# Four transitions and both routings reordered in a two-layer attention, Fourier and mixture-of-experts forward pass

## The chip, the core and the metric

The kernel runs on one core of a Trainium2 chip. The metric is the device time of one execution in microseconds (us). The engines are named as the profile names them: PE is the matrix engine (PEld its weight loads), DVE the vector engine, ACT the scalar engine, POOL the engine that issues indirect DMAs here, and SP the queue that issues most weight loads.

## What is computed

The reference runs DEPTH = 2 layers over 256 context tokens and 256 latent tokens of width 1024. Cut to what matters:

```python
for i in range(DEPTH):
    last = i == DEPTH - 1
    h_l = modulate(rmsnorm(x, g_norm1[i]), sh1, sc1)      # latents; h_c likewise for the context
    out_l, out_c = token_mixer(h_l, h_c, ...)             # differential attention, Fourier mixing, gates
    x = x + ga1 * out_l
    h2_l = modulate(rmsnorm(x, g_norm2[i]), sh2, sc2)
    y = moe(tokens of h2, ...)                            # 512 tokens in layer 0, 256 latents in layer 1
    x = x + ga2 * y_latents                               # and ctx = ctx + cga2 * y_context in layer 0
return rmsnorm(x, g_final)

def moe(h, w_router, b_router, w_e_gate, w_e_up, w_e_down):
    aff = sigmoid(h @ w_router); sel = aff + b_router
    # best group of 4 experts by its top-2 sum, then the top 2 experts in it
    w_top = w_top / sum(w_top)                            # the token's shares
    for e in range(16):
        he = silu(h @ w_e_gate[e]) * (h @ w_e_up[e])
        y = y + gates[:, e:e + 1] * (he @ w_e_down[e])
```

## The kernel before

Each engine runs its own program, written out by hand in order, and the programs meet at semaphores; nothing reorders an engine's queue. Weights stream from memory in chunks of 512 KB (two blocks of 128 rows by 512 columns). In layer 0 and in the mixers each chunk is split in two: ACT copies a rounded half into `w_hi` (`split_hi`, L593), DVE subtracts it into `w_lo` (`split_lo`, L597), and PE multiplies in three products (L601 to L603). SP loads a chunk's slot again when the DVE has split it (`lo_ready`).

**Start.** The tokens are transposed, the conditioning's weights are multiplied as they land (`ada_chunk`, L877), ACT copies the sums out (`empty_ada`, L1444), PE transposes them (L886), DVE forms shift and scale (`adaln`, L1780) and `norm` (L1765, L1768) with `norm_apply` on ACT (L1410, L1414) makes the first layer's input, block by block; PE's first product wants two blocks (`n_lo`). Ahead of `empty_ada` and `adaln` stand the splits of the first four weight chunks on both engines. When all eight blocks are there, POOL issues 20 zero-fills of 512 KB (L734 to L738), and behind them in its queue the next part of the conditioning's weights, which PE multiplies between the weight chunks of layer 0.

**Routing** (`route`, `experts_tokens`). DVE finds each token's two experts as one-hot rows and signals `asg`; PE turns them into ranks (L1133, L1135); DVE meanwhile computes the tokens' shares (L1950 to L1955, eight small instructions), then reads the ranks (L1963, L1966) and compares them with a ramp to get `pick`, the one-hot placing of tokens in an expert's slots (L1973, four experts at a time). In layer 0, PE multiplies `pick` with the token numbers (`slot_ids`, L1143), DVE writes them as `ids` (L1979), and POOL gathers the tokens of experts 0 to 3 from `hbuf` with indirect DMAs (`fetch`, L760). `hbuf` is written by ACT's queue from the transposed tokens (L1612, semaphore `h_out`), and POOL waits for it ahead of the first gather. PE transposes the gathered rows (`turn_tokens`, L1166), ACT and DVE split them (L1618, L2124), and the first expert's products begin. In layer 1, PE multiplies the tokens directly with `pick` (`turn_pair`, L1209).

**Between the layers.** The experts' rows come back by indirect DMA (L790). DVE weighs and adds the two of each latent tile (`weigh_results`, L1747 and the helper line L1727, semaphore `y_sum`). For each of eight feature blocks k, PE puts expert 15's rows (`place15`, L902) and the transposed sum (L907) in a bank `("yL", k)`, DVE adds it to X (`add_results`, L1727), ACT squares it (L1424). When all eight are turned, PE sums the squares (`side_sum`, L895). DVE has the splits of three chunks (L597) between `add_results` and the inverse root (`side_inverse`, L1731). Then follow the normalised blocks and the first products.

**End.** In layer 1 the expert weights stream through a ring of 30 slots (L685) with no split; SP loads a slot again when PE has used it (`r_used`). For the last two experts PE adds the rows itself: `result1(15)` on DVE (L2169), `put(15)` on PE (L1281). The other experts' rows are gathered by POOL (L809), and DVE adds them in `gathered(t)` (L1727) for tile 0 and tile 1, with the last `result1` between the two. The sum, the last norm and the store follow (L2272, L1711, L2275, L714).

## Time and profile before

| | us |
|---|---|
| median of 3 runs | 1504.95 |
| the runs | 1502.72, 1504.95, 1509.1 |
| the profiled execution's own time | 1510.52 |
| its span, first to last instruction | 1508.6 |
| what lies around the span | 1.9 |
| PE busy | 1389.7 (92%) |
| DVE busy | 798.7 (53%) |
| ACT busy | 667.9 (44%) |

The span is measured inside the profiled execution; its own time is that of the whole execution. A busy share is the mean over stages with different limits, so the rows below are read by stage.

### The profile page before, as it was taken

The page shows a single profiled execution, that of the slowest core. Times are in us where ns is not written, and L with a number is a line of the kernel's source. Part 1 is how long each engine was busy: PE and PEld are TensorE (multiplying, and loading weights), DVE is VectorE, ACT ScalarE, POOL GpSimd, SP SyncE. Part 2 cuts the span into 40 slices and gives each one's busy share as a digit, 9 for nine tenths or more (in the row PEclk, how much of TensorE's full clock was granted, in tenths as well). Part 3 has the DMA queues.
Part 4 walks back from the last instruction along what each step waited for, and adds up shares of the span by engine and source line. Part 5 has one row for each costly group of instructions (what it writes and reads, how often), then busy time and mean ns, then how long its engine had stood idle before and what let it go on. Part 6 is the DMA issues. An engine that isn't in the chain of part 4 may idle for free.

```text
span 1508.6 us, 21616 instructions
## 1 busy us (share of the span) xinstructions
PE 1389.7 (92%) x8144; PEld 1055.6 (70%) x8144; DVE 798.7 (53%) x1317; ACT 667.9 (44%) x1105; POOL 170.6 (11%) x195
## 2 busy tenths in 40 slices
PE   4899999999998994999999996999998897999995
PEld 2677778885556873788888876998895695655651
DVE  1412354415774626899999976477328665111113
ACT  3532122334664315588888865563346633000001
POOL 5300110001320001041111111000000000000001
PEclk8899999999998996999999997999999898999998
DMA  9873564335872323699999984364341168999996
GB/s 361 312 304 126 196 237 154 97 98 187 256 228 85 97 99 134 211 397 382 397 380 373 365 325 161 98 184 151 99 126 57 57 224 306 415 415 415 415 415 257
DMA packets 117064, 361.92 MB, mean 240 GB/s; under 512 B 13938, under 2 KB 14259, under 8 KB 116338
## 3 DMA queue, kind: packets, MB, share of 16 engines
q1 hardware_dynamic: 91232, 272.81, 49.2%
q0 software_dynamic: 24992, 85.77, 15.8%
q10 hardware_dynamic: 754, 2.15, 0.4%
q8 instruction: 58, 0.95, 0.3%
q14 instruction: 28, 0.23, 0.0%
HBM read 341.38 MB, written 29.36 MB: 246 GB/s over the span
## 4 chain that ended last, share of the span: by engine, by line
PE 83%; DMA 7%; DVE 5%; ACT 3%; issue 1%; POOL 0%; ACTq 0%; SPq 0%; POOLq 0%; DVEq 0%
PE ps L601 18%; PE ps L603 18%; PE ps L602 18%; PE ps L1226 7%; PE ps L1248 3%; PE ps L877 3%; PE ps L1006 2%; PE ps L1029 2%; PE ps L1209 2%; DMA w_raw<-in_w_ada 2%; DMA ring<-in_w_e_down 1%; PE ps L1017 1%; DMA ring_h<-in_w_e_down 1%; PE ps L1166 1%; DMA w_raw<-in_w_in 1%
## 5 line engine op out<-in xcount | busy, mean ns | idle before, releaser
L597 DVE TENSOR_TENSOR w_lo<-w_raw,w_hi 128x1024 fp32r<-128x1024 f32 x224 | 270.6, 1223 | 322.9 <-ACT w_hi L593 321.4
L593 ACT ACTIVATE w_hi<-w_raw 128x1024 fp32r<-128x1024 f32 x224 | 235.7, 1058 | 333.1 <-PE ps L603 316.2
L601 PE MATMUL ps<-h_hi,w_hi 128*128 128x512 f32 (+1 forms) x704 | 249.6, 355 | 11.7 <-DVE h_lo L1768 6.4
L602 PE MATMUL ps<-h_lo,w_hi 128*128 128x512 f32 (+1 forms) x704 | 247.6, 352 | 0.0
L603 PE MATMUL ps<-h_hi,w_lo 128*128 128x512 f32 (+1 forms) x704 | 247.5, 352 | 0.0
L601 PEld LDWEIGHTS ps<-h_hi,w_hi 128*128 128x128 f32 x704 | 134.4, 191 | 34.1 <-DVE h_lo L1768 6.7
L603 PEld LDWEIGHTS ps<-h_hi,w_lo 128*128 128x128 f32 x704 | 134.3, 191 | 18.8
L602 PEld LDWEIGHTS ps<-h_lo,w_hi 128*128 128x128 f32 x704 | 134.4, 191 | 18.4
L597 DVE TENSOR_TENSOR w_lo_more<-w_raw,w_hi_more 128x1024 fp32r<-128x1024 f32 x96 | 114.6, 1222 | 4.0
L593 ACT ACTIVATE w_hi_more<-w_raw 128x1024 fp32r<-128x1024 f32 x96 | 101.0, 1060 | 22.8 <-PE ps L603 18.9
L564 POOL DMA_DIRECT2D w_raw<-in_w_ada x84 | 60.3, 727 | 338.0 <-PE ps L877 333.0
L1488 ACT ACTIVATE att_e<-ps,aneg 128x512 f32<-128x512 f32 (+1 forms) x96 | 58.2, 611 | 48.8 <-DVE aneg L1848 48.0
L1226 PE MATMUL ps<-ring,xT 128*64 128x256 f32 x560 | 65.3, 382 | 0.9 <-DMA ring<-in_w_e_up 0.9
L1226 PEld LDWEIGHTS ps<-ring,xT 128*64 128x64 f32 x560 | 40.2, 137 | 24.6 <-issue 6.1
L1847 DVE TENSOR_REDUCE amax<-ps 128x2 f32<-128x1024 f32 (+1 forms) x48 | 50.2, 1046 | 13.1 <-PE ps L1006 13.1
L601 PE MATMUL ps<-w_hi,xg_hi 128*128 128x512 f32 x128 | 52.7, 411 | 4.8 <-DVE xg_lo L2124 4.8
L1649 ACT ACTIVATE sg<-ps 128x256 f32<-128x256 f32 x16 | 6.1, 383 | 112.9 <-PE ps L1226 112.9
L1006 PE MATMUL ps<-qk 64*128 64x512 f32 (+1 forms) x192 | 49.0, 590 | 6.1 <-ACT att_e L1488 4.7
L1029 PEld LDWEIGHTS ps<-v_tok,att_at 128*128 128x128 f32 x320 | 39.5, 192 | 19.3 <-issue 13.3
L603 PE MATMUL ps<-w_hi,xg_lo 128*128 128x512 f32 x128 | 51.9, 406 | 0.0
L602 PE MATMUL ps<-w_lo,xg_hi 128*128 128x512 f32 x128 | 51.9, 406 | 0.0
L1029 PE MATMUL ps<-v_tok,att_at 128*128 128x128 f32 x320 | 48.4, 290 | 3.8 <-ACT att_at L1497 2.7
(325 smaller groups left out, 2558.5 us busy)
## 6 DMA issues: line engine op xcount, KB each, us to landing
w_raw<-in_w_ada POOLq DMA_DIRECT2D x84, 512.0 KB, 5.3
w_raw<-in_w_e_gate SPq DMA_DIRECT2D x64, 512.0 KB, 5.5
w_raw<-in_w_e_up SPq DMA_DIRECT2D x64, 512.0 KB, 7.7
w_raw<-in_w_e_down SPq DMA_DIRECT2D x64, 512.0 KB, 6.9
w_raw<-in_w_in SPq DMA_DIRECT2D x56, 512.0 KB, 3.8
ring<-in_w_e_up SPq DMA_DIRECT2D x40, 512.0 KB, 15.0
w_raw<-in_w_gate SPq DMA_DIRECT2D x32, 512.0 KB, 4.7
ring<-in_w_e_down SPq DMA_DIRECT2D x32, 512.0 KB, 15.3
```

The lines of the kernel that those rows point to most:

```text
L564: sp.dma_start(ada_slot(m), w_chunk(w_ada[layer], CK * ch, CW * g)).then_inc(ada_in[m if m < AF else m % AB], 16)
L593: act.activation(whi(n), raw[:, slot(n), :, :], ACT.Copy).then_inc(hi_ready, 1)
L597: dve.tensor_tensor(wlo(n), raw[:, slot(n), :, :], whi(n).bitcast(F32), ALU.subtract).then_inc(lo_ready, 1)
L601: pe.matmul(acc, sh, mh, start=first, stop=False, skip_group_check=True)
L602: pe.matmul(acc, sh, ml, start=False, stop=False, skip_group_check=True)
L603: return pe.matmul(acc, sl, mh, start=False, stop=last, skip_group_check=True)
L877: m = pe.matmul(ps[r0:r0 + AROWS, 7, 0:AC], at_g, ada_slot(m_)[:, k, half * AC:(half + 1) * AC], start=first, stop=last, skip_group_check= ...
L1006: m = pe.matmul(ps[:, 2 * (j % 2) + m_, 0:keys(q)], QK[d, h, q * P:(q + 1) * P], QK[d, HEADS + h, 0:keys(q)], start=True, stop=True)
L1029: m = pe.matmul(ps[:, 6, 0:P], AT[:, t % 2, k * P:(k + 1) * P], V[:, k, h * P:(h + 1) * P], start=k == 0, stop=k == nk - 1, skip_group_che ...
L1226: m = pe.matmul(ps[HC * half:HC * (half + 1), 0 if kind == "g" else 1, 0:DE // 2], xT1[:, (e // 2) % 2, kt, HC * (e % 2):HC * (e % 2 + 1)] ...
L1488: act.activation(E[:, b, m_, 0:keys(q)], ps[:, 2 * b + m_, 0:keys(q)], ACT.Exp, bias=aneg[:, b, m_:m_ + 1], scale=ATT_SCALE, accum_out=asu ...
L1847: link(dve.tensor_reduce(amax[:, b, :], ps[:, 2 * b:2 * b + 2, 0:keys(q)], AX.X, ALU.max))
```

## The change

Only orders and waits change; no product, transfer or elementwise result is added or left out (one comparison of 4 experts is cut in two, of 1 and 3, and the `ids` of the first four experts are written by two instructions instead of one).

1. Start. DVE copies `rinv` and splits two chunks, not four, ahead of `adaln`; ACT splits two ahead of `empty_ada` and a third behind it. Chunk 2 and 3 are split inside `norm` (DVE at k = 1 and 4) and chunk 3 inside `norm_apply` (ACT at k = 2).
2. Routing of layer 0. The comparison, ids and gather of expert 0 come first, then those of experts 1 to 3; the shares are computed behind the comparisons.
3. Routing of layer 1. The shares are computed behind the four comparisons.
4. Between the layers. PE puts expert 15's rows of six banks down ahead of the wait for `y_sum`, and the sums of squares are woven between the turned blocks, three blocks behind.
5. End. DVE's `gathered(1)` stands ahead of `result1(15)`.

The core of the diff:

```diff
@@ -773,7 +774,9 @@
 
                 pool.wait_ge(h_out, 16 * len(tiles[i]))
                 wait_emptied(pool, (i, "ids", 0))
-                for e in range(4):
+                fetch(0)
+                wait_emptied(pool, (i, "ids", 1))
+                for e in range(1, 4):
                     fetch(e)
...
-        def turn_results(side, ts):
-
+        def last_expert(side, k, t0, t1):
+            pe.matmul(bank((side, k))[:, t0 * P:t1 * P], ytile[:, 1, k * P:(k + 1) * P], place15[:, t0 * P:t1 * P],
+                      start=True, stop=False, skip_group_check=True)
+
+        def turn_rows(side, k, t0, t1):
+            for t in range(t0, t1):
+                m = pe.matmul(bank((side, k))[:, t * P:(t + 1) * P], y2[:, t, k * P:(k + 1) * P], ident,
+                              start=False, stop=True, skip_group_check=True)
+            m.then_inc(tile_done, 1)
+
+        def turn_context():
+            pe.wait_ge(y_sum, 4)
             for k in range(KT):
-                take_tile(pe, (side, k))
-                pe.matmul(bank((side, k))[:, ts[0] * P:(ts[-1] + 1) * P], ytile[:, 1, k * P:(k + 1) * P],
-                          place15[:, ts[0] * P:(ts[-1] + 1) * P], start=True, stop=False, skip_group_check=True)
-                if k == 0:
-                    pe.wait_ge(y_sum, 2 if side == "yL" else 4)
-                for t in ts:
-                    m = pe.matmul(bank((side, k))[:, t * P:(t + 1) * P], y2[:, t, k * P:(k + 1) * P], ident,
-                                  start=False, stop=True, skip_group_check=True)
-                m.then_inc(tile_done, 1)
+                take_tile(pe, ("yC", k))
+                last_expert("yC", k, 0, 2)
+                turn_rows("yC", k, 0, 2)
+
+        def turn_latents():
+            key = (1, "n1")
+            c0, c1, _ = side_cols["n1_1"]
+            for k in range(BANKS - 1):
+                take_tile(pe, ("yL", k))
+                last_expert("yL", k, 2, 4)
+            pe.wait_ge(y_sum, 2)
+            for k in range(KT + 3):
+                if k < KT:
+                    turn_rows("yL", k, 2, 4)
+                if 1 <= k < KT - BANKS + 2:
+                    take_tile(pe, ("yL", k + BANKS - 2))
+                    last_expert("yL", k + BANKS - 2, 2, 4)
+                if k == 3:
+                    take_tile(pe, key)
+                if k >= 3:
+                    pe.wait_ge(n_sq, KT * sq_order.index("n1_1") + k - 2)
+                    m = pe.matmul(bank(key)[:, c0:c1], ones, sqL[:, k - 3, :], start=k == 3, stop=k == KT + 2)
+                    m.then_inc(n_squ if k < KT + 2 else tile_done, 1)
...
             c0 = col0[i]
-            if i:
-                side_sum("n1_1", (1, "n1"))
...
-            def slot_ids(g, acc):
-                pe.wait_ge(picked, g + 1)
-                for e in range(4):
+            def slot_ids(e0, e1, acc):
+                for e in range(e0, e1):
                     for t in tl:
-                        m = pe.matmul(acc[:, 2 * e:2 * e + 2], pick[:, t, 4 * g + e, :], tokr[:, t, :],
+                        m = pe.matmul(acc[:, 2 * (e % 4):2 * (e % 4) + 2], pick[:, t, e, :], tokr[:, t, :],
                                       start=t == tl[0], stop=t == tl[-1], skip_group_check=True)
...
             if i == 0:
-                key = (i, "ids", 0)
-                take_tile(pe, key)
-                slot_ids(0, bank(key)).then_inc(tile_done, 1)
+                for part, (e0, e1) in enumerate(((0, 1), (1, 4))):
+                    key = (i, "ids", part)
+                    take_tile(pe, key)
+                    pe.wait_ge(picked, part + 1)
+                    slot_ids(e0, e1, bank(key)).then_inc(tile_done, 1)
...
@@ -1412,6 +1439,8 @@
                 if split:
                     act.wait_ge(n_hf, o + k + 1)
                     act.activation(Hhi[:, k, :], hf[:, k % 2, :], ACT.Copy).then_inc(n_hi, 1)
+                    if k == 2:
+                        split_hi(act, 3)
...
-        for ch in range(4):
+        for ch in range(2):
             split_hi(act, ch)
         empty_ada(0)
+        split_hi(act, 2)
...
+                if split and k in (1, 4):
+                    split_lo(dve, 2 if k == 1 else 3)
...
+        def gate_shares(i):
+
+            t0 = tiles[i][0]
+            v = lambda t_: t_[:, t0:]
...
             if i == 0:
-                slot_ids(0)
-                for ch in range(4):
+                picks(0, 1)
+                slot_ids(0, 0, 1)
+                picks(1, 4)
+                gate_shares(i)
+                for ch in range(2):
+                    split_lo(dve, exp0[i] + ch)
+                slot_ids(1, 1, 4)
+                for ch in range(2, 4):
                     split_lo(dve, exp0[i] + ch)
                 return
-            for g in range(1, 4):
-                picks(g)
+            for g in range(4):
+                picks(4 * g, 4 * g + 4)
+            gate_shares(i)
...
-        for ch in range(4):
-            split_lo(dve, ch)
         wait_tile(dve, (0, "n1"))
         dve.tensor_copy(rinv[:, :], bank((0, "n1"))).then_inc(free_dve, 1)
         wait_emptied(dve, (0, "n1"))
+        for ch in range(2):
+            split_lo(dve, ch)
         adaln(0, 0, 0, 4, mod_a)
...
                 dve.wait_ge(y_in[2], 32 * DEPTH)
                 gathered(0)
-                result1(NE - 1)
                 dve.wait_ge(y_in[3], 32 * DEPTH)
                 gathered(1)
+                result1(NE - 1)
```

First place, DVE in the routing of layer 0, from the offsets of unpicked experts (`off`) to the splits of the first expert's weights; `w_184` and `wsum` are the shares' parts. Before:

```order
L1948 TENSOR_SCALAR off<-asg 128x64
L1950 TENSOR_TENSOR ta<-oh_181,aff 128x64
L1951 TENSOR_REDUCE w_184<-ta 128x4
L1950 TENSOR_TENSOR ta<-oh_182,aff 128x64
L1951 TENSOR_REDUCE w_184<-ta 128x4
L1952 TENSOR_TENSOR wsum<-w_184 128x4
L1953 RECIPROCAL wsum<-wsum 128x4
L1955 TENSOR_TENSOR gates<-w_184,wsum 128x4 x2
L1963 COPY rank<-ps 128x80
L1966 TENSOR_TENSOR mrank<-rank,off 128x64
L1973 TENSOR_TENSOR pick<-mrank,cst 128x4x512
L1979 TENSOR_SCALAR ids<-ps 128x4
```

And of the change (line numbers shifted by the edit):

```order
L1980 TENSOR_SCALAR off<-asg 128x64
L2000 COPY rank<-ps 128x80
L2003 TENSOR_TENSOR mrank<-rank,off 128x64
L2009 TENSOR_TENSOR pick<-mrank,cst 128x4x128
L2015 TENSOR_SCALAR ids<-ps 128x1
L2009 TENSOR_TENSOR pick<-mrank,cst 128x4x384
L1987 TENSOR_TENSOR ta<-oh_181,aff 128x64
L1988 TENSOR_REDUCE w_184<-ta 128x4
L1987 TENSOR_TENSOR ta<-oh_182,aff 128x64
L1988 TENSOR_REDUCE w_184<-ta 128x4
L1989 TENSOR_TENSOR wsum<-w_184 128x4
L1990 RECIPROCAL wsum<-wsum 128x4
```

The shares moved from ahead of the ranks to behind the second comparison, and the comparison of 512 columns a tile became one of 128 and one of 384 with an `ids` row between them.

Second place, PE between the layers, the end of the turned blocks and the sums of squares before:

```order
L902 MATMUL ps<-place_last,ytile 128x256
L907 MATMUL ps<-cst,y_130 128x128 x2
L902 MATMUL ps<-place_last,ytile 128x256
L907 MATMUL ps<-cst,y_130 128x128 x2
L895 MATMUL ps<-sq_latent,cst 128x256 x8
L601 MATMUL ps<-h_hi,w_hi 128x256
L602 MATMUL ps<-h_lo,w_hi 128x256
```

And the beginning of the same work in the change, where y_130 is the weighed sum of the gathered rows:

```order
L902 MATMUL ps<-place_last,ytile 128x256 x6
L907 MATMUL ps<-cst,y_130 128x128 x4
L902 MATMUL ps<-place_last,ytile 128x256
L907 MATMUL ps<-cst,y_130 128x128 x2
L902 MATMUL ps<-place_last,ytile 128x256
L907 MATMUL ps<-cst,y_130 128x128 x2
L935 MATMUL ps<-sq_latent,cst 128x256
L907 MATMUL ps<-cst,y_130 128x128 x2
L935 MATMUL ps<-sq_latent,cst 128x256
```

Six of expert 15's products stand together at the front, and the sums of squares no longer wait for the last block.

Third place, DVE at the end of layer 1, from the last expert's gated rows to the last result, before:

```order
L2155 TENSOR_TENSOR he_95<-ps,sg_94 128x256
L2161 COPY heT_96<-ps 128x256
L1727 SCALAR_TENSOR_TENSOR y_last<-y_last,gates,token_major 128x1024
L1727 SCALAR_TENSOR_TENSOR y_last<-y_last,gates 128x1024
L2169 TENSOR_TENSOR ytile_97<-ps,ga_half 128x512
L1727 SCALAR_TENSOR_TENSOR y_last<-y_last,gates,token_major 128x1024
L1727 SCALAR_TENSOR_TENSOR y_last<-y_last,gates 128x1024
```

And of the change:

```order
L2197 TENSOR_TENSOR he_95<-ps,sg_94 128x256
L2203 COPY heT_96<-ps 128x256
L1757 SCALAR_TENSOR_TENSOR y_last<-y_last,gates,token_major 128x1024
L1757 SCALAR_TENSOR_TENSOR y_last<-y_last,gates 128x1024
L1757 SCALAR_TENSOR_TENSOR y_last<-y_last,gates,token_major 128x1024
L1757 SCALAR_TENSOR_TENSOR y_last<-y_last,gates 128x1024
L2211 TENSOR_TENSOR ytile_97<-ps,ga_half 128x512
```

The product of `ytile_97` (result1 of expert 15) moved behind both pairs of additions to `y_last`.

## Rows read from the trace of the kernel before

**Rows 1.** Timeline, start: start us, duration us, engine, line, operation, idle before

```profile
33.89 1.08 PE L877 MATMUL ps<-ada_more,cond 128*32 128x256 f32 x8 [0.93 <-DMA ada_more<-in_w_ada]
...
38.02 0.36 ACT L1444 ACTIVATE ada_row_h<-ps 128x256 f32<-128x256 f32 x1
...
38.53 0.66 PE L886 MATMUL ps<-cst,ada_row_h 128*128 128x128 f32 x2 [3.56 <-ACT ada_row_h L1444]
...
40.00 0.42 DVE L1780 TENSOR_REDUCE mod<-ps 128x8 f32<-128x16 f32 x4
```

**Rows 2.** Timeline of POOL's zero-fills, then the chain behind them (start, us, what)

```profile
56.20 4.25 POOL L734 DMA_DIRECT2D hsort<-zrow  x8 [18.01 <-DVE h_lo L1768]
...
72.91 25.89 DMA w_raw<-in_w_ada
```

**Rows 3.** Timeline of DVE, PE, ACT's queue and POOL, routing of layer 0

```profile
581.87 0.23 DVE L1950 TENSOR_TENSOR ta<-oh,aff 128x64 f32<-128x64 f32 x1
...
584.23 2.29 DVE L1973 TENSOR_TENSOR pick<-mrank,cst 128x2048 fp32r<-128x2048 f32 x1
...
584.02 0.33 ACTq L1612 DMA_DIRECT2D hbuf<-h_tok  x1
...
586.67 3.54 PE L1143 MATMUL ps<-tokr,pick 128*128 128x2 f32 x16 [3.72 <-DVE pick L1973]
...
590.25 0.16 DVE L1979 TENSOR_SCALAR ids<-ps 128x4 uint32<-128x4 f32 x1 [3.73 <-PE ps L1143]
...
591.33 1.17 POOL L760 DMA_INDIRECT xg<-hbuf,ids  x1 [131.96 <-DVE ids L1979]
...
597.09 1.96 PE L1166 MATMUL ps<-cst,xg 128*128 128x128 f32 x8 [6.88 <-DMA xg<-hbuf,ids]
```

**Rows 4.** DMA issues by line: count, KB each, median us to landing

```profile
hbuf<-h_tok ACTq DMA_DIRECT2D x4, 512.0 KB, 3.0
```

**Rows 5.** One tile's view, the 16 gathers (xg<-hbuf,ids, L760)

```profile
DMA to landing us min/median/max: 4.3/8.6/11.1
```

**Rows 6.** Chain, the last indirect store of layer 0

```profile
897.89 2.59 DMA ybuf<-ytile,row_of
```

**Rows 7.** Timeline of PE and DVE between the layers

```profile
913.25 1.22 PE L907 MATMUL ps<-cst,y 128*128 128x128 f32 x4 [6.49 <-DVE y L1727]
...
923.50 3.49 DVE L597 TENSOR_TENSOR w_lo<-w_raw,w_hi 128x1024 fp32r<-128x1024 f32 x3
```

**Rows 8.** Chain between the layers, one block's part at either clock

```profile
915.33 0.85 PE ps L907 x4
...
922.18 0.43 PE ps L902 x2
```

**Rows 9.** Busy by windows: PE, PEld, DVE, ACT, POOL, clock, DMA share, GB/s

```profile
912.00:913.00 1.00, 0.00 (x0) 0.00 (x0) 1.00 (x1) 0.00 (x0) 0.00 (x0) 0.50 1.00 363
```

**Rows 10.** Timeline of PE and DVE, routing of layer 1

```profile
1263.20 0.58 PE L1135 MATMUL ps<-asg,cst 128*128 128x32 f32 x4
...
1264.82 0.21 DVE L1963 COPY rank<-ps 128x48 f32<-128x48 f32 x1
```

**Rows 11.** Windows, from the ring's first refill to the last weights

```profile
1271.00:1275.00 4.00, 3.17 (x29) 2.67 (x30) 2.34 (x12) 1.88 (x2) 0.00 (x0) 1.00 0.04 13
...
1275.00:1493.00 218.00, 210.97 (x1574) 123.41 (x1570) 34.47 (x73) 17.33 (x35) 17.54 (x18) 1.00 1.02 408
```

**Rows 12.** Timeline of DVE and PE at the end

```profile
1496.66 0.69 DVE L2169 TENSOR_TENSOR ytile<-ps,ga_half 128x512 f32<-128x512 f32 x1 [4.73 <-PE ps L1248]
...
1497.41 1.99 PE L1281 MATMUL ps<-ytile,put_back 64*128 64x512 f32 x8 [0.80 <-DVE ytile L2169]
...
1499.90 2.36 DVE L2272 TENSOR_TENSOR y_last<-ps,y_last 128x1024 f32<-128x1024 f32 x2
```

**Rows 13.** One line's view, POOL's last four gathers (L809)

```profile
L809 POOL DMA_INDIRECT y_last<-yhalf,loc x4: 937/958/989, 1479.0 to 1482.8; - x4
...
DMA to landing us min/median/max: 7.2/9.3/10.8
```

30 lines of the change are left out of this document (15 added, 15 removed).

## The prediction

> **What bounds the kernel now.** The page's shares came first: PE is busy 92% of the span, so what can be gained lies in the places where it stands. The list of waits and the chain that ended last then named the places, and the timeline of each was read engine by engine; the DMA's columns in the windows say whether a gain made early can last. Five places matter. At the start PE's transposes of the conditioning's sums stand 3.56 us for ACT's copy, which sits behind weight splits, and DVE's reduction starts at 40.00 [rows 1]. At 72.9 to 98.8 the chain is a 25.89 us transfer queued behind POOL's zero-fills, so for a while not PE but the transfers set the time [rows 2]. In layer 0's routing PE waits 6.88 us for the gathered tokens and starts on them at 597.09 [rows 3]. Between the layers it waits 6.49 us for the weighed rows [rows 7]. At the end it stands while DVE works. In layer 1 the ring's transfers are idle from 1271 to 1275 (share 0.04) and then full (1.02) until 1493, with PE busy 211 of 218 us [rows 11]. The refill at 1275 waits for PE's use of the first slots, so it moves with PE, and a gain made ahead of it reaches the end.
>
> **The change, part by part.** The times are those of the profiled execution.
>
> *Start.* The last conditioning product ends at 33.89 + 1.08 = 34.97, but ACT copies only at 38.02, since two more splits waited for their weights. Behind two splits it copies at about 35.0; 0.36 of copy, 0.15 of handing over and 0.66 of transposes put the reduction at about 36.25 instead of 40.00 [rows 1]. That is 3.75. The split of chunk 2 on ACT lies under PE's transposes and DVE's reductions; DVE's two splits in the norm lie in the idle time that DVE has while ACT makes each block. The split of chunk 3 on ACT is covered by nothing: it stands between blocks 2 and 3 and costs one split, about 1.1 (DVE's three take 3.49, 1.16 each [rows 7]; ACT's is taken as equal). PE has weights for two blocks by then and does not see it, but POOL does: the zero-fills wait for the eighth block (56.20) and the 25.89 us transfer is queued behind them [rows 2]. So the eighth block and the queue come 3.75 - 1.1 = 2.65 earlier. PE comes 3.75 earlier to the place and waits 1.1 more. I take **2.7**; bounds 1.9 (the DMA gives back some) and 3.75 (the queue drains faster).
>
> *Routing of layer 0.* Expert 0's pick is a quarter of the 2.29 us comparison, 0.6, and starts at 584.23 at the latest, since the shares leave the way. PE's 16 products take 3.54, so four take 0.9, and DVE's row 0.16: the ids stand by 586.0 at the latest, against 590.41 [rows 3]. That is 4.4 or more, but POOL waits for `hbuf` first: the last write is issued at 584.02 and such a write lands after 3.0 [rows 3, 4], so at 587.0. POOL took 0.92 from the ids to its start (590.41 to 591.33), so the gather starts at 588.0, 3.3 earlier. How long it takes is open. This one took 591.33 to 597.09, 5.76 up to PE's start [rows 3], with expert 1's first weights loading beside it; the shortest of the 16 took 4.3 [rows 5]; an indirect store of the same size took 2.59 with less beside it [rows 6]. The loads now start about 2 us behind the gather instead of with it, so I take 4.3, and 0.2 to PE: 592.5, a gain of **4.6**. Low end 3.3, with 5.76 kept. The high end is set by another wait: PE also waits until the ids of experts 1 to 3 are written, and ahead of these in DVE's queue stand the ids of expert 0, three quarters of the comparison (1.7), the shares (at most the 2.36 between 581.87 and 584.23, [rows 3]) and two splits (2.3), so 592.5 by the latest start. The ranks are read earlier by some 0.7 to 1.0, if they are ready as early as in layer 1 [rows 10]; that wait then ends at about 591.5, a gain of 5.6. What else is queued behind DVE's waiting ids row are the splits that give SP its slots back; these loads are for expert 1, wanted after all of expert 0's first products. The gathers of experts 1 to 3 move behind the second ids; the first of them too is wanted only then.
>
> The Trainium skill (DMA: Bandwidth & Descriptors, Anatomy of one DMA) puts a transfer issued from GpSimd at about 2.0 us plus the bytes at 436 GB/s. For these 512 KB that is an estimate of 3.2 us from the page. By it the tokens land ahead of the second ids and the gain of this part is 5.6, the sum 12.7; the row of 4.3 gives 4.6, and the forecast goes by the row.
>
> *Between the layers.* PE has the rows at 913.25, and DVE's last addition to X ends as the three splits start, at 923.50 [rows 7]. Ahead of that addition stood 15 parts of one block each, of 0.85 us at half clock and 0.43 at full [rows 8]. In the change 14 stand there: eight turned blocks, two of expert 15's, four sums. The sums of squares come off PE's way behind the last block, but that gives nothing: DVE's 3.49 us of splits stand between its last addition and the inverse root, and they now cover the sums entirely. What counts is only when the last block is added. If the clock stays as it was, one part less: 0.5. If PE is at full clock from 913.25, the 14 parts take 6.0 and the hand-over 0.7, so 3.5 is gained. Ahead of the rows PE was at half clock (0.50 [rows 9]) after 6.49 us of standing; in the change it does six parts there, 2.6 at full clock, and stands some 4.5. I take the middle, **2.0**.
>
> The Trainium skill (TensorE: Matmul & The Clock Gate, HAM oscillation) tells of kernels whose matmul bursts are each followed by a wait for data and therefore each start at half clock. Read so, it speaks against this part: six small products and then a wait change nothing in the clock, the gain is 0.5, and the sum 10.2.
>
> *Routing of layer 1.* The ranks are done at 1263.20 + 0.58 = 1263.78 and were read at 1264.82, when the shares were finished [rows 10]. The pick and PE's pair move up by **1.0**. The shares then lie under PE's pair. Bounds 0.8 and 1.2.
>
> *End.* Between the last `result1` (ends 1497.35) and the sum (1499.90) lay 2.55 of `gathered(1)` [rows 12]. It moves into time in which DVE stood, if its rows are there: the last gather starts at 1482.8 and the longest took 10.8 [rows 13], so at 1493.6, and the additions end at 1496.2, ahead of 1496.66. The sum then waits for the first half of PE's put, 1497.41 + 1.0 = 1498.4. Gain **1.4**, bounds 1.0 and 1.6.
>
> Sum: 2.7 + 4.6 + 2.0 + 1.0 + 1.4 = 11.7. From the profiled execution's 1510.52 that makes 1498.8. This execution is 5.57 above the median of the runs, so the forecast is 1504.95 - 11.7 = 1493.3. About 0.5% (7.5 us) is what a measurement of this kernel can tell from no change.
>
> **The rivals.**
> - *All parts pay near their value*, chance 0.58: 10.2 to 15.0 gained, 1490.0 to 1494.8.
> - *Two parts at their low ends*, 0.24: the gather still takes 5.76 and the clock between the layers stays at half. 2.7 + 3.3 + 0.5 + 1.0 + 1.4 = 8.9, so 1496.1. The gather's own row speaks for it, the load that now starts later against it.
> - *The transfers give the gains back*, 0.14: if the zero-fills' queue, layer 0's weight stream and the ring set the time, only the two last parts remain, 2.4, so 1502.6. For it: a DMA share of 1.02 over the last 218 us. Against it: the idle 4 us ahead of them [rows 11].
> - *Slower*, 0.04: `result1(15)` now stands behind the wait for the last gather. It costs as soon as that lands after 1494.1, and undoes its own part 1.4 later. If it took twice the longest seen, 21.6, it would land at 1504.4 and put `result1` 10.3 later: 1505, no gain at all. Only later still is the kernel slower; the latest seen leaves 0.5 us of room.
>
> **How the numbers follow.** The time is that of the first case. The first two cases reach 1490.0 to 1496.1; the runs before spread over 6.4 us, so the range is 1488.5 to 1499.5. Faster by over 0.5%: 0.84, the first two cases with a little of the third; within it 0.13; slower 0.03.
>
> **What would show it.** ACT's copy at about 35.0 and DVE's reduction at 36.3; PE ending its wait for the conditioning's weights at about 96.1. POOL's first gather released by the `hbuf` write, 3.3 earlier against the routing, and PE's transposes 4.6 earlier. Six products of `place_last` together, then the clock at or near full when the rows come, the splits still ahead of the inverse root. The ring's idle gap as long as before. `result1(15)` last on DVE without a wait for the gather. I am wrong if a gather lands late, if PE's other wait in the routing decides, or if the first gap in layer 0's or layer 1's stream grows by what was gained.

## The result and the profile after

The changed kernel takes **1501.92 us** (median of 20 runs, 1496.88 to 1505.9); the kernel before takes 1507.25 beside it (20 runs, 1502.72 to 1512.51). The ratio is **0.9954, 95% interval 0.9943 to 0.9965**: 6.9 us gained (5.3 to 8.6), where 11.7 were forecast; the two medians differ by 5.3. The time lies outside the range 1488.5 to 1499.5. The profiled execution (span 1497.4, its own time 1499.25) is 11.3 below that of before (1510.52), nearly the forecast; it is one pair of executions, and the runs below show that this pair overstates the gain.

The start, on ACT, PE, DVE and POOL: the rows that answer to [rows 1] and [rows 2]. Columns are start, duration, engine, line, operation, idle before.

```profile
33.40 1.06 ACT L594 ACTIVATE w_hi<-w_raw 128x1024 fp32r<-128x1024 f32 x1 [2.28 <-DMA w_raw<-in_w_in]
34.37 0.37 ACT L1473 ACTIVATE ada_row_h<-ps 128x256 f32<-128x256 f32 x1
34.88 0.66 PE L889 MATMUL ps<-cst,ada_row_h 128*128 128x128 f32 x2 [0.91 <-ACT ada_row_h L1473]
35.63 0.41 DVE L1812 TENSOR_REDUCE mod<-ps 128x8 f32<-128x16 f32 x4
52.76 4.25 POOL L735 DMA_DIRECT2D hsort<-zrow  x8 [15.57 <-DVE h_lo L1800]
```

ACT's copy comes 3.65 earlier, DVE's reduction 4.37, the zero-fills 3.44. The chain behind them then reads:

```profile
69.80 25.32 DMA w_raw<-in_w_ada
```

Those weights land at 95.1 instead of 98.8. Routing of layer 0, against [rows 3]:

```profile
581.99 0.69 DVE L2009 TENSOR_TENSOR pick<-mrank,cst 128x512 fp32r<-128x512 f32 x1
582.42 0.33 ACTq L1642 DMA_DIRECT2D hbuf<-h_tok  x1
583.44 0.16 DVE L2015 TENSOR_SCALAR ids<-ps 128x1 uint32<-128x1 f32 x1 [0.76 <-PE ps L1167]
586.61 1.08 POOL L761 DMA_INDIRECT xg<-hbuf,ids  x1 [130.12 <-DMA hbuf<-h_tok]
589.32 0.15 DVE L2015 TENSOR_SCALAR ids<-ps 128x3 uint32<-128x3 f32 x1
591.53 1.95 PE L1193 MATMUL ps<-cst,xg 128*128 128x128 f32 x8 [3.43 <-DMA xg<-hbuf,ids]
```

The ids of expert 0 stand 3 us before the gather starts, since the `hbuf` write releases it, as forecast. The gather then takes 586.61 to 591.53, 4.92, up to PE's start. Between the layers, against [rows 7]:

```profile
901.36 2.86 PE L902 MATMUL ps<-place_last,ytile 128*128 128x256 f32 x12 [2.15 <-issue]
908.00 2.07 PE L907 MATMUL ps<-cst,y 128*128 128x128 f32 x8 [3.78 <-DVE y L1757]
924.47 0.58 PE L602 MATMUL ps<-h_hi,w_hi 128*128 128x256 f32 x1 [6.90 <-DVE h_lo L1772]
...
916.28 3.48 DVE L598 TENSOR_TENSOR w_lo<-w_raw,w_hi 128x1024 fp32r<-128x1024 f32 x3
```

Expert 15's products stand ahead of the wait, and the splits follow the rows by 8.28 instead of 10.25. One sign is missing: the clock was not at full when the rows came. It was 1.00 from 905 to 907 us and fell while PE waited 3.78 us (the windows' columns are those of [rows 9]):

```profile
908.00:909.00 1.00, 1.00 (x4) 1.00 (x5) 0.00 (x0) 0.00 (x0) 0.00 (x0) 0.50 1.03 387
```

It was back at 1.00 from 911 us, where the kernel before had half clock until about 919. The ring still stands idle ahead of its refill, for about 3.5 us instead of the 4 of [rows 11], so the gain made ahead of it is not swallowed there:

```profile
1260.00:1263.00 3.00, 2.10 (x20) 1.73 (x20) 1.78 (x8) 1.88 (x2) 0.00 (x0) 1.00 0.04 11
1263.00:1481.00 218.00, 211.59 (x1580) 123.86 (x1576) 34.99 (x76) 17.35 (x35) 17.54 (x18) 1.00 1.01 408
```

Routing of layer 1 and the end, against [rows 10] and [rows 12]:

```profile
1252.64 1.00 PE L1160 MATMUL ps<-asg,cst 128*128 128x32 f32 x4
1255.05 5.83 PE L1236 MATMUL ps<-pick,h_rows 128*128 128x128 f32 x32 [1.41 <-DVE pick L2009]
...
1485.56 0.69 DVE L2211 TENSOR_TENSOR ytile<-ps,ga_half 128x512 f32<-128x512 f32 x1 [0.83 <-PE ps L1275]
1486.31 3.78 PE L1308 MATMUL ps<-ytile,put_back 64*128 64x512 f32 x8 [0.79 <-DVE ytile L2211]
1488.50 1.22 DVE L2314 TENSOR_TENSOR y_last<-ps,y_last 128x1024 f32<-128x1024 f32 x1 [2.25 <-PE ps L1308]
1490.14 1.22 DVE L2314 TENSOR_TENSOR y_last<-ps,y_last 128x1024 f32<-128x1024 f32 x1 [0.41 <-PE ps L1308]
```

The order is the forecast one, and `result1(15)` waits for no gather. But PE runs slow: the ranks take 1.00 instead of 0.58, and the put 3.78 instead of 1.99, so DVE waits for it twice (2.25 and 0.41).

### The profile page after: what moved, and what is told of

It reads as the page before. It is cut to its first block, busy times and chain, and to the rows that moved or that the text cites. A ratio compares the mean times of both kernels' runs of the same rounds, so it can differ in the third digit from the quotient of the medians.

```text
span 1497.4 us, 21622 instructions
## 1 busy us (share of the span) xinstructions
PE 1388.3 (93%) x8144; PEld 1054.0 (70%) x8144; DVE 797.8 (53%) x1319; ACT 668.0 (45%) x1105; POOL 170.0 (11%) x195
## 4 chain that ended last, share of the span: by engine, by line
PE 83%; DMA 7%; DVE 4%; ACT 4%; issue 1%; ACTq 0%; POOL 0%; SPq 0%; DVEq 0%; POOLq 0%
PE ps L602 19%; PE ps L604 18%; PE ps L603 18%; PE ps L1253 7%; PE ps L1275 3%; PE ps L880 3%; DMA w_raw<-in_w_ada 3%; PE ps L1056 2%; PE ps L1236 2%; PE ps L1033 2%; DMA ring<-in_w_e_down 1%; DMA ring_h<-in_w_e_down 1%; PE ps L1193 1%; PE ps L1044 1%; DMA w_raw<-in_w_in 1%
```

## The experiments

Theory A: the parts pay as their places showed, and the rest is chance of single executions. Its rivals, and the theories D to N that came later, are named in the expectations. "At half clock" means a granted clock of 0.50 in the windows, "at full clock" 1.00. A "filling" is an added matmul whose result is overwritten. In the runs below the three groups of the change are **start**, **routing 0** (ids tile split, shares behind the picks in layer 0) and **later** (between the layers, layer 1's shares, end).

**The kernel before, again.** No edit.

> The kernel before once more, unchanged, for a second profile of it. Theory A (the pair of profiles overstates the gain by chance): the profiled pair shows 11.2 us, of which 3.3 arose between 924 and 1252 us, where nothing was changed, in the attention of layer 1 (granted clock 0.89 before against 0.96 after in the stretch 1130 to 1210). The 20 times of before lie in two heaps, near 1505.5 and near 1511. By A an execution of the lower heap shows a clock near 0.95 in that stretch and is about 3 us shorter there, and the rest of its time lines is the same within 1 us. Rival B (the parts give their gains back on most executions): the place does not matter, this profile shows layer 1's attention as slow as the first one. Ratio to before: 1.000 by both.

Measured 0.9998 (0.9981 to 1.0015). The first row is this run in layer 1's attention, where nothing is changed in any kernel:

```profile
1130.00:1215.00 85.00, 72.91 (x469) 53.44 (x469) 60.88 (x127) 55.85 (x147) 0.56 (x1) 0.96 0.23 76
```

and this is the first profile of the same kernel:

```profile
1130.00:1215.00 85.00, 74.48 (x449) 53.52 (x449) 60.15 (x131) 54.71 (x147) 0.56 (x1) 0.90 0.22 74
```

The same work with the clock at 0.96 and at 0.90 of full; the second profile passes there 2.4 us faster. It is not faster in all: it was 4.1 behind when it came there, where A expected the rest to be the same within 1 us. So A is right on this place and wrong on the whole: the sum over many such places varies. Over 136 executions of before that were timed beside these experiments, time and mean granted clock go together (correlation -0.83): the 38 with a clock under 0.9585 take 1510.5 on average, the 41 over 0.9615 take 1504.4.

**One group at a time.** Start alone:

```
-        for ch in range(4):
+        for ch in range(2):
             split_hi(act, ch)
         empty_ada(0)
+        split_hi(act, 2)
```

> The kernel before with the part on the start alone (weight splits behind the conditioning, two splits later in the first norm). In the changed kernel the first product after the conditioning's weights came 3.7 us earlier, but the token sums of layer 0 ended only 2.05 earlier. Theory A (a lasting gain of the predicted size, the loss in between being chance of the clock): 2.7 us, ratio 0.998, and 3.7 earlier at the ada weights and still 3 or more earlier before the routing. Rival B (the transfers of layer 0 give most of it back): under 1.5 us, ratio 0.999 to 1.000, with PE waiting longer for a load around 350 to 370 us.

Routing 0 alone:

```
-                slot_ids(0)
+                picks(0, 1)
+                slot_ids(0, 0, 1)
+                picks(1, 4)
+                gate_shares(i)
```

> The kernel before with the routing of layer 0 alone changed: expert 0's pick and ids first, the shares behind the picks; layer 1's routing as before. Theory A: PE starts on expert 0's tokens about 4 us earlier relative to the start of the routing (3.95 in the changed kernel) and all of it stays to the end: ratio 0.9973. Rival B (the weight stream of layer 0's experts, DMA share 0.98, gives it back before the end): the tokens 4 us earlier but the last experts of layer 0 under 2 us earlier, ratio 0.9985 or more.

Later parts alone:

```
-            turn_results("yL", (2, 3))
+            turn_latents()
...
                 gathered(0)
-                result1(NE - 1)
                 dve.wait_ge(y_in[3], 32 * DEPTH)
                 gathered(1)
+                result1(NE - 1)
```

> The kernel before with the three later parts alone: expert 15's products ahead of the wait between the layers, layer 1's shares behind its picks, and the last gather's addition ahead of the last result. Start and layer 0's routing as before. Theory A (as predicted, 2.0 + 1.0 + 1.4): 4.4 us, ratio 0.997. Rival C (the clock takes back what the two last give: PE cooled, its rank product and its put at half clock, so 0.3 and 0.2 are left of 1.0 and 1.4): 2.5 us, ratio 0.9983.

Ratios: start 0.9972 (0.9954 to 0.999), routing 0 0.9979 (0.9963 to 0.9994), later 0.9976 (0.996 to 0.9992). Each interval holds A's value, but it is 2.3 us or more wide to either side and holds rival values too (0.9985 for routing 0, 0.9983 for the later parts). The start's profile was 3.2 ahead behind the conditioning's weights and 2.6 ahead of the routing, where A said 3 or more; the tokens of routing 0 came 3.2 earlier after the assignment instead of 4, and kept that up to 905 us. So the same was asked the other way round.

**One group left out.** The changed kernel again (no edit), and three kernels with one group as before, each the reverse of a diff above.

> The changed kernel once more, unchanged. The three groups alone gained 0.28%, 0.21% and 0.24%, 0.73% together (about 11 us), and the whole change gained 0.46% (about 7). Theory D (no part takes from another; both figures belong to one gain of 8 to 9 and the rest is the spread of single times, 6 to 11 us for one kernel): ratio 0.9935 to 0.9950. Rival E (the parts take from each other, 2 us or more): 0.9950 or above again. The profile: by A its clock in layer 1's attention or around the routings lies elsewhere than in the first profile of the same kernel, by up to a few us of half clock.

> The changed kernel with its start as before; routing of layer 0 and the three later parts changed. Theory D: the two groups add to 0.45% as each did alone (ratio 0.9955), 4 us above the changed kernel of the same runs. Rival E (the start and the rest overlap): within 2 us of the changed kernel, though the start alone gave 0.28%.

> The changed kernel with layer 0's routing as before (one ids tile, shares ahead of the picks); start and later parts changed. Theory D: ratio 0.9948, 3 us above the changed kernel. Rival E: within 1 us of it.

> The changed kernel without the three later parts: start and layer 0's routing changed, the rest as before. Theory D: ratio 0.9951, 3.5 us above the changed kernel. Rival E: within 1.5 us of it. In the profile the gain carried into the place between the layers should be 4.5 to 5 us by both, and the clock between the layers and in layer 1 free to differ.

Ratios: the changed kernel 0.9963 (0.9947 to 0.9979), without start 0.9961, without routing 0 0.9976, without later 0.9974. A fit of one price per group to all 206 times of these nine kernels and of before beside them gives **start 1.8, routing 0 2.5, later 2.4** (each plus or minus 1.0), sum 6.7. By the conditions set ahead, D (prices add) and E (parts take from each other) come out mixed. The whole change (0.9963) lies in E's range, not in D's 0.9935 to 0.9950, and leaving out the start costs nothing (0.9961), as E says. Leaving out routing 0 or the later parts costs 3.6 and 3.2 us by medians, near D's 3 and 3.5. The groups alone sum to 0.73% and the whole gives 0.37 to 0.46%. Against a fit with a free price for each combination, adding prices does worse by an amount that chance would give in about 8 of 100 cases. So adding is compatible with the times, and an overlap of the start with the rest is not excluded.

Their ten profiles say where. In each, one group is as before in five and changed in five; columns are us, each the mean of five (shortest to longest):

```
stretch                                  as before            changed              pays  forecast
offset to before's profile at 550 us     +0.4 (-1.1 to 2.9)   -1.3 (-2.6 to 0.3)   1.7   2.7 (start)
routing 0: asg to POOL's gather           9.96 (9.95 to 9.97)  6.82 (6.81 to 6.83)  3.1   3.3
  POOL's gather to PE's first tokens      5.35 (5.17 to 5.76)  5.09 (4.72 to 5.68)  0.3   1.3
between: PE has rows to first product    17.88 (17.11 to 18.60) 17.02 (16.45 to 17.84) 0.9 2.0
routing 1: asg to first ring product     10.06 (9.69 to 10.59) 9.94 (9.84 to 10.08)  0.1  1.0
end: result1(15) on DVE to last store    8.91 (8.91 to 8.92)  8.14 (7.66 to 8.86)  0.8   1.4
attention 1, unchanged (1100 to 1225)    -1.6 (-2.9 to 0.0)   -1.6 (-2.8 to -0.1)  0.0   0
```

The parts pay 6.8 in sum. The end is taken here from DVE's start on the last `ytile`; the 0.4 and 0.1 that two expectations below give for it are from a stretch that also held PE's last four down products, which ran long or short by their clock with no part of the change in them. Two things stand out. Before's profile holds the longest gather and the longest way between the layers of its five. And where PE works right behind a wait, the same program is long or short by its clock. The second profile of the changed kernel shows it against the rows of the first, between the layers and at the end:

```profile
910.72 2.08 PE L907 MATMUL ps<-cst,y 128*128 128x128 f32 x8 [4.73 <-DVE y L1757]
928.52 0.58 PE L602 MATMUL ps<-h_hi,w_hi 128*128 128x256 f32 x1 [6.90 <-DVE h_lo L1772]
...
1493.99 1.99 PE L1308 MATMUL ps<-ytile,put_back 64*128 64x512 f32 x8 [0.79 <-DVE ytile L2211]
...
1495.24 2.36 DVE L2314 TENSOR_TENSOR y_last<-ps,y_last 128x1024 f32<-128x1024 f32 x2 [1.30 <-PE ps L1308]
```

17.80 between the layers instead of 16.47; the put in 1.99, and the sum without a second wait.

**PE kept at work in its waits (theory F).** Matmuls whose results are overwritten stand ahead of a wait:

```
+        def fill(dst, n):
+            for _ in range(n):
+                pe.matmul(dst[:, 0:P], ones, ident, start=True, stop=True, skip_group_check=True)
...
+            fill(bank(("yL", BANKS - 1)), 14)
             pe.wait_ge(y_sum, 2)
```

> The changed kernel with matmuls added whose results are overwritten (ones by the identity, 128 columns) in PE's waits of layer 0's routing: 20 before the transposes of the features, 4 before the ranks, 5 and 7 before the two ids tiles, 14 before the gathered tokens, 9 before each of the first two experts' first products. Two profiles of the changed kernel have the clock at half for 34 us between 577 and 631. Theory F (half clock after waits is what costs, and decides what a part pays): the clock stays at 1.00 through most of that stretch, PE's first products take 0.4 us instead of 0.6, and the kernel is 3 to 5 us faster than the changed one (ratio 0.993). Rival G (the transfers of the experts' weights set the time right behind, DMA share 0.98 from 700 to 905): clock at 1.00, but the gain is gone by 700 us, ratio as the changed kernel's, 0.996. Rival H (the added work delays PE): ratio above 0.997.

> The changed kernel with such matmuls in the later waits: 8, 14 and 24 between the layers, 12 and 8 in layer 1's routing, 3 ahead of its pair, 6 ahead of the last put. In the profiles the routing of layer 1 pays 0.2 and the end 0.1 where 1.0 and 1.4 were forecast, and the put took 3.78 us at half clock instead of 1.99. Theory F: the pair comes 0.7 to 1 us earlier against the picks, the put takes about 2 us, half clock between the layers vanishes: 2 to 4 us faster than the changed kernel, ratio 0.994. Rival I (the parts pay little for other reasons: DVE's chain at the end, the ring's transfers): clock up, time as the changed kernel's.

> The changed kernel with both groups, and 20 such matmuls behind the conditioning, 4 and 12 in the two attentions' first wait and 7 at their end. Theory F: mean clock 0.98 or more, 6 to 10 us faster than the changed kernel (ratio 0.989 to 0.992), and its own executions spread by 4 us or less instead of 9, since the spread follows the clock (time and clock of before's executions correlate with r = -0.89). Rival G/H: ratio 0.995 or above.

> The kernel before with such matmuls in its own waits at the same places: 14 at the start, the same in the attentions and in the routings 20 and 12, 4 and 8, then 14 ahead of layer 0's ids and 26 behind them, 9 ahead of the first two experts' products, 24 and 12 between the layers, 6 ahead of the pair, 6 ahead of the put. Theory F: it is faster than before by 6 us or more, and with the clock out of the way the difference to warm_all is the sum of the parts at full clock: 7 to 9 us if the waits were sized rightly (gather 3.4 instead of 4.6). Rival: the difference stays at the 7 of the pair without them.

Measured: routing 0 alone 0.9961 (0.9949 to 0.9974); later places 0.9916 (0.9897 to 0.9936), 1494.88 us; all places **0.9905 (0.9887 to 0.9923), 1492.52**, 9.4 below the changed kernel by medians, 7.4 by the ratios; before with fillings 0.9967 (0.9949 to 0.9985). F is right on the whole, and on the later places they pay more than its 2 to 4 us (7.0 by medians). The six times of the kernel with all fillings lie within 3.1 us. That is not the clock alone: the kernel before with fillings has the same mean clock (0.983 against 0.984), and its twelve times spread over 9.3 us. In routing 0 the clock rose to 0.92 (columns as above; the first row is the changed kernel's):

```profile
560.00:605.00 45.00, 26.55 (x150) 21.08 (x148) 34.39 (x88) 26.33 (x42) 3.31 (x3) 0.70 0.43 151
```

```profile
560.00:605.00 45.00, 36.61 (x264) 31.95 (x262) 32.43 (x76) 25.48 (x42) 4.34 (x3) 0.92 0.38 136
```

and the timeline of this kernel there reads:

```profile
588.11 2.11 POOL L761 DMA_INDIRECT xg<-hbuf,ids  x1 [130.04 <-DMA hbuf<-h_tok]
...
594.38 1.95 PE L1205 MATMUL ps<-cst,xg 128*128 128x128 f32 x8 [3.29 <-DMA xg<-hbuf,ids]
```

but the time hardly fell: 0.9961 is neither F's 0.993 nor above H's 0.997, and lies beside the 0.9954 and 0.9963 of the changed kernel. From 600 to 650 us this profile gains 1.6 on before's, where the five profiles with the changed routing lose 0.5 on average: the clock does pay. Ahead of that the gather started 7.42 behind the assignment instead of 6.83 and took 6.27 (588.11 to 594.38), longer than in the ten profiles above; together 1.8 lost. The fillings don't explain it (H): the last `hbuf` write is issued 2.6 behind the assignment as without them, and with the same fillings here the kernel with all of them and the best version below have the gather at 6.83 and take 4.98 and 5.37. The offset then stays the same up to 905 us, so G falls. Why the times of this run show no gain stays open. In before with fillings, the profile has the assignment 4.36 ahead of the pair instead of 3.42, so its fillings were too many there; its distance to the changed kernel with all fillings, 0.6% or 9 us, is rather too large a measure of the change at full clock.

**The later parts at full clock.**

```
                     if side == "yL":
+                        take_tile(pe, ("yL", 1))
+                        fill(bank(("yL", 1)), 22)
                     pe.wait_ge(y_sum, 2 if side == "yL" else 4)
```

> The kernel with start and layer 0's routing changed and the three later parts as before (as in the run that left them out), with the added matmuls of the later places: 22 ahead of the rows between the layers, 24 behind the side sum, 12 and 8 in layer 1's routing, 3 ahead of the pair, 6 ahead of the put. It differs from the run with the later fillings in the three parts alone, and there all three stand at full clock. In the profiles without added matmuls the three parts together pay 1.4 (between the layers 0.9, routing 0.1, end 0.4) against a forecast of 4.4. Theory F (the clock takes the difference): at full clock they pay 0.9 in the routing, 1.0 at the end and 0.7 or more between, so this run is 2.6 to 3.5 above the one with later fillings, near 1497 to 1498. Rival L (the parts are small whatever the clock): under 1.5 above it.

Measured 0.9924 (0.9895 to 0.9953), 1496.32: 1.4 above the kernel with the later fillings by medians, 2.4 by means, each of only six runs. It does not separate F (2.6 to 3.5) from L (under 1.5). The profiles help at two places. Here the pair stands right behind the fillings, first in this kernel, then in the one with the parts:

```profile
1254.45 1.62 PE L886 MATMUL ps<-cst 128*128 128x128 f32 x6 [1.39 <-DVE rank L1996]
1255.87 6.03 PE L1228 MATMUL ps<-pick,h_rows 128*128 128x128 f32 x32
```

```profile
1254.11 0.91 PE L886 MATMUL ps<-cst 128*128 128x128 f32 x6 [0.46 <-DVE rank L2017]
1254.97 4.04 PE L1251 MATMUL ps<-pick,h_rows 128*128 128x128 f32 x32
```

The first ran at a clock of 0.50 from 1254 to 1260 us in spite of its fillings, so this kernel was not at full clock throughout, as its expectation wanted. In the second the clock was 1.00 and the 32 products take 4.04; in the changed kernel 5.83. Between the layers the clock is 1.00 in both, and they differ by 0.70 (15.66 and 14.96), so there the part is worth 0.7 at full clock.

**The start, with fillings.** Fillings of 4 and 8 ahead of the two waits for the conditioning's weights, first in a version in which they share the bank with the conditioning's sums (which are then other numbers), then in a bank of their own:

```
+            if b == 5 and ch >= 2:
+                fill(ps[:, 7, P * 2:], 4 * (ch - 1))
             pe.wait_ge(*ada_landed(m_))
```

> The start part alone, with 4 and 8 added matmuls in PE's two waits for the conditioning's weights near 94 and 96 us. In the profiles the start's gain is 3.2 at 60 us; behind 96 us the clock drops to half for a stretch near 108 in 5 of 8 profiles with the new start and in 1 of 6 without, and the offset to the kernel before is then 2.1 to 3.4 worse. Theory M (this drop is what takes the start's gain from 3.2 to the 1.8 of the fit over all timed runs): no drop, offset at 150 us 3 or more, and the time 1 us or more under start_alone, ratio 0.9965. Rival N (the loss lies elsewhere, in the first attention or the transfers): the offset at 150 holds, but the ratio stays at 0.998.

> The start part alone, with 4 and 8 added matmuls in PE's two waits for the conditioning's weights near 94 and 96 us, now written to a bank of their own: in the earlier run of this kind they stood in the bank in which the conditioning's sums were being accumulated, so that the conditioning, the tokens' routing and all that follows were other numbers and its time is not comparable. Theory M (the clock's drop behind these waits takes the start's gain from 3.2 to about 1.8): no half clock from 95 to 115 us, offset to the kernel before 2 or more at 150 us in the profile, ratio 0.9965 and 1 us or more under the start alone. Rival N (the weights themselves land only 2.0 to 3.7 us earlier, and the rest of the loss is in the attention): ratio 0.998 as in the start alone (0.9972).

The first gave 0.9995 (0.9979 to 1.0011) and isn't comparable. The second gave 1.0009 (0.9997 to 1.0021), and its profile shows why its time can't judge M:

```profile
95.00 0.64 PE L877 MATMUL ps<-w_raw,cond 128*32 128x256 f32 x8 [0.21 <-DMA w_raw<-in_w_ada]
95.57 2.05 PE L883 MATMUL ps<-cst 128*128 128x128 f32 x16
97.55 0.64 PE L877 MATMUL ps<-w_raw,cond 128*32 128x256 f32 x8
```

The eight fillings took 2.05, more than the 1.35 us of wait that they were to fill, so PE came to the landed weights late. The clock stayed at 1.00 there, and the profile is 1.3 ahead of before's behind them and at 150 us, less than M's 2 or more. That the times show no gain at all stays open. Where the start's gain goes is seen in the other runs. The weights land at 95.7, 95.2, 96.6 and 96.8 in the start alone, the two profiles of the changed kernel and the one without later parts: 2.0 to 3.7 earlier, not always 3.7. The second profile of the changed kernel:

```profile
94.66 0.64 PE L880 MATMUL ps<-w_raw,cond 128*32 128x256 f32 x8 [1.17 <-DMA w_raw<-in_w_ada]
96.64 0.64 PE L880 MATMUL ps<-w_raw,cond 128*32 128x256 f32 x8 [1.34 <-DMA w_raw<-in_w_ada]
```

```profile
96.00:112.00 16.00, 15.36 (x68) 12.63 (x69) 1.31 (x4) 4.29 (x8) 1.05 (x2) 0.89 0.38 146
```

PE stood twice, and the clock then was at 0.89 (it was 1.00 in the first profile, and 1.00 in before's). The kernel before can show it too; its second profile has

```profile
96.00:112.00 16.00, 13.93 (x79) 10.45 (x68) 2.08 (x3) 5.64 (x8) 2.85 (x4) 0.89 0.56 198
```

This gives the price of the drop. From PE's start on these weights to 116 us, each of the eight profiles with the drop, of whatever kernel, loses 1.4 to 1.6 us against before's first profile, and each of the others less than 0.1. The five plain profiles with the new start are 2.6 earlier than the five without at PE's start on the weights, and 2.3 earlier behind that stretch: two of the five have the drop, against one of five. Counting also the kernel with the late splits below and those whose fillings leave the start alone, it is six of nine with the new start. So M's cause is real and costs 1.5 us each time, and the landing that comes later in some profiles (N) takes a share beside it. That the new start brings the drop more often is only indicated by so few profiles. The step from 2.3 to the 1.7 at 550 us lies between 400 and 500 us, in the first attention, and its cause is open.

**The loads beside the first gather.**

```
+                slot_ids(1, 1, 4)
-                for ch in range(2):
+                for ch in range(4):
                     split_lo(dve, exp0[i] + ch)
-                slot_ids(1, 1, 4)
-                for ch in range(2, 4):
-                    split_lo(dve, exp0[i] + ch)
```

> The changed kernel with one difference in layer 0's routing: DVE writes the ids of experts 1 to 3 ahead of all four weight splits, so the loads of further expert weights start behind the first gather's bytes. Forecast for this gather was 4.3 us from POOL's start to PE's; the changed kernel's profiles show 4.7 to 5.7, mean 5.1, the kernel before's 5.2 to 5.8, mean 5.35. Theory J (loads beside it lengthen it): 4.3 or less here. Rival K (the gather has a length of its own, whatever runs beside): 4.7 to 5.3, and no gain in time; expert 0's second half may then wait for weights.

Measured 0.9946 (0.9927 to 0.9965), 1497.7, level with the changed kernel's 0.9954. The gather:

```profile
588.48 1.08 POOL L761 DMA_INDIRECT xg<-hbuf,ids  x1 [130.09 <-DMA hbuf<-h_tok]
591.22 1.24 POOL L761 DMA_INDIRECT xg<-hbuf,ids  x1 [1.66 <-DVE ids L2015]
593.16 1.96 PE L1193 MATMUL ps<-cst,xg 128*128 128x128 f32 x8 [2.98 <-DMA xg<-hbuf,ids]
```

4.68, against 4.72 as the shortest before: near K's 4.7 to 5.3 and not J's 4.3 or less. It is one execution, and SP's loads start 3.1 behind POOL here instead of 1.7, still ahead of the landing. So loads beside it are not most of what keeps it above 4.3; that they lengthen it a little is not excluded.

**The best version.** First more fillings (32 ahead of the features, 18 ahead of the tokens, 20 ahead of expert 15's products), then the former counts with the splits behind all ids:

```
-            fill(bank(key), (20, 12)[i])
+            fill(bank(key), (32, 12)[i])
```

> The version that beats both kernels, with more of the added matmuls where the clock still fell in its profile: 4 and 8 near 94 us, 12 instead of 7 at the end of the attentions, 32 instead of 20 ahead of layer 0's features, 18 instead of 14 ahead of the tokens, 20 instead of 8 ahead of expert 15's products. Theory F: mean clock 0.987 or more and 1 to 3 us under the last one (1490 to 1491.5). Rival H (the added work begins to delay PE's own): 1492 or more.

> The changed kernel with the added matmuls of warm_all, the 4 and 8 of the conditioning in a bank of their own, and the weight splits behind all ids as in splits_late. Theory F: the gain of warm_all (ratio 0.9905) with 0.5 to 2 us more, ratio 0.989 to 0.9905, single times within 4 us of each other. Rival H (the fillings in the routing delay the tokens, as in the run with 32 and 18 of them): 0.991 or more, and the distance from the assignment to POOL's gather over 6.9 us.

The first took 1498.53 (0.9941), with its conditioning's sums disturbed as above, so it isn't comparable. From the assignment to POOL's gather it needs 8.65 instead of 6.83, but expert 0's ids stand as early as with the former counts (3.95 behind the assignment) and the last `hbuf` write is issued as early (2.6). So that too many fillings delayed it (H) isn't shown. The second takes **1490.64 us, ratio 0.9896 (0.9881 to 0.9912)** over four runs, within F's forecast (0.989 to 0.9905) and the fastest of all, with the gather's start at 6.83 and the clock nearly full in the windows in which the changed kernel had 0.70, 0.89 and 0.87:

```profile
560.00:605.00 45.00, 37.07 (x278) 32.35 (x277) 34.99 (x91) 26.48 (x42) 3.31 (x3) 0.96 0.44 159
905.00:950.00 45.00, 43.45 (x326) 41.79 (x326) 27.79 (x40) 25.81 (x47) 0.00 (x0) 1.00 0.44 137
...
1250.00:1285.00 35.00, 34.10 (x285) 25.22 (x286) 10.07 (x43) 4.23 (x7) 1.02 (x1) 0.99 0.94 366
```

## Why the prediction was wrong

The time missed the forecast by 8.6 us (1501.9 against 1493.3). Most places named did pay, but every term of the sum was too large, three of the five (between, routing 1, end) because PE's clock behind a wait was taken as better than it was. Point by point:

- **The base, 2.3.** The forecast set out from 1504.95, the median of three runs. Twenty runs gave 1507.25, and all 156 timed beside these kernels have a median of 1508.0. "5.57 above the median" was therefore about 2.5: the profiled execution was ordinary, the three runs were short.
- **Routing 0, forecast 4.6; 3.4 in the profiles, 2.5 (1.5 to 3.5) in the times.** The step up to POOL's gather was right almost to the digit (3.1 for 3.3, and the `hbuf` write released it). The step that failed is "I take 4.3": the shortest of 16 gathers was taken for this one. That shortest is the third gather in before's profile, while the first landed 5.51 after its issue. In the ten profiles PE starts on it after 4.7 to 5.8. Its 5.76 in before's profile was itself the longest of five, so 1.3 was expected from a stretch that could give 0.3. The low end, 3.3, was the better value.
- **Between the layers, forecast 2.0; 0.9.** The middle of 0.5 and 3.5 assumed that the clock would gain from the earlier products. It was at 0.50 again when PE worked on the rows: the first eight products took 2.07 or 2.08 in all five profiles with the part, twice what they take at full clock. With the clock full throughout, the part is worth 0.7, near the low end. The rest is how long a given execution has the rows at half clock.
- **Routing 1, forecast 1.0 with bounds 0.8 and 1.2; 0.1.** The shares left the way and the pair did come 0.9 earlier where the ranks ran at full clock (2.50 from the assignment instead of 3.43), and 0.3 where they didn't. What stood behind it was not counted: the pair's 32 products take 4.04 at full clock and 5.4 to 6.7 in these profiles, and the pairs that started earlier were the longer ones (6.6 to 6.7 after 2.50, 5.8 to 5.9 after 3.12). The bounds had no term for it.
- **End, forecast 1.4 with bounds 1.0 and 1.6; 0.8.** With the put at full clock it is 1.25 (7.66 against 8.91), within the bounds; in the two of five with a put of 3.78 it is 0.1 or less. The put was priced at 1.99 because the one trace showed that.
- **Start, forecast 2.7; 1.7 in the profiles, 1.8 (0.8 to 2.8) in the times.** Every step up to the zero-fills was right (3.4 earlier instead of 2.65, as the copy came sooner). Behind them the weights land 2.0 to 3.7 earlier, 2.6 on average against the other five, which is the forecast. The step that failed is that this gain stays. Where the clock fell right behind, that took 1.5 us, 0.3 on average over these ten, and another 0.6 went in the first attention, for a reason that is open. Whether the new start brings the lower clock more often isn't settled.
- **Rivals.** The second one (two parts at low ends, 8.9) comes nearest and named the two parts that missed most, if by little, but it has the later three terms at 2.9 where they pay 1.8, and by its price the time would be 1496.1; no transfer gave a gain back for good, the ring's gap stayed, and the last gather was in time.

The common step is one of method: each term was read from one execution, and a pair of executions even seemed to confirm the sum (11.3), which was luck. In this kernel one execution can differ from another by 11 us, and its time goes with PE's mean granted clock (correlation -0.83). The Trainium skill (TensorE: Matmul & The Clock Gate, HAM oscillation) tells of matmul bursts that start at half clock because each follows a wait for data. The prediction read it as a rival for one part; in these traces it bears on the whole kernel: with work in the waits the mean granted clock went from 0.962 to 0.984 and the time down by 9.4 (medians).

## What to carry to other kernels

Price an edit from several executions, and set a term that rests on the shortest or the longest of a kind at its usual length. Behind each wait of PE ask what the next products cost at half clock, since a start one microsecond earlier may leave more of them there. And where PE stands for microseconds, cheap matmuls into a bank that is about to be overwritten can pay more than shortening the wait, as long as they end before what it waits for.

## What the runs showed of the hardware

- Useless work made the kernel faster: 193 added matmuls (386 in the records, 51.8 us busy) took the changed kernel from 1501.9 to 1492.5 us, and the spread of its times was 3.1 (6 runs) instead of 9.0 (20 runs). In the kernel before, 194 such matmuls left a spread of 9.3 (12 runs).
- One added matmul of ones by identity, 128 columns, shows as two records and took 0.26 us at full clock (2.05 for eight), twice the 0.12 of a transpose of that size (16 in 1.97).
- A stretch at half clock between 96 and 112 us, shown as 0.89 to 0.93 over the window, cost 1.4 to 1.6 us in each of the eight profiles that have it.
- The kernel before took 1499.63 to 1513.59 us over 156 runs; the mean granted clock of a run says most of where it lies.
